# Cross attention: scores and values as three products of rounded parts

### Which function is being tuned?

```python
XA_HEADS = 4
XA_HEAD_DIM = D_MODEL // XA_HEADS          # 1024 // 4

def memory_cross_attention(h, mem_n, w_q, w_kv, w_o):
    B, S, _ = h.shape
    q = (h @ w_q).reshape(B, S, XA_HEADS, XA_HEAD_DIM)
    kv = (mem_n @ w_kv).reshape(B, mem_n.shape[1], 2, XA_HEADS, XA_HEAD_DIM)
    k, v = kv[:, :, 0], kv[:, :, 1]
    s = jnp.einsum('bthd,bmhd->bhtm', q, k).astype(jnp.float32) * (XA_HEAD_DIM ** -0.5)
    p = jax.nn.softmax(s, axis=-1).astype(v.dtype)
    o = jnp.einsum('bhtm,bmhd->bthd', p, v).reshape(B, S, D_MODEL)
    return o @ w_o
```

### What was edited?

The scores of all eight heads (four in each layer) and the values of five (heads 0 and 2 of both layers, head 3 of layer 1) are computed as three products of rounded high and low parts. ScalarE writes the high parts of keys, queries, values and transposed weights; GpSimd subtracts to get the low parts of keys and values, VectorE those of queries and weights. The parts live in slots of ASH, ASL, HNH and HNL. In each iteration VectorE does the subtractions of `dve_xa_low` ahead of the block's eviction, and ScalarE makes the copy of the next query right after that of a head's transposed weights.

```diff
@@ -2506,6 +2506,12 @@
         QX = carve(2, 2, T2)
         SX = carve(2, 2, T2)
         PX = carve(2, 2, T2)
+        KXH, KXL = ASH[:, 4:6, 0:T2], ASL[:, 4:6, 0:T2]
+        QXH, QXL = ASH[:, 6:8, 0:T2], ASL[:, 6:8, 0:T2]
+        VALUES = {0: (ASH[:, 0:2, 0:T2], ASL[:, 0:2, 0:T2]), 2: (HNH[:, 0:2, 0:T2], HNL[:, 0:2, 0:T2]),
+                  3: (HNH[:, 4:6, 0:T2], HNL[:, 4:6, 0:T2])}
+        WEIGHTS = {0: (ASH[:, 2:4, 0:T2], ASL[:, 2:4, 0:T2]), 2: (HNH[:, 2:4, 0:T2], HNL[:, 2:4, 0:T2]),
+                   3: (HNH[:, 6:8, 0:T2], HNL[:, 6:8, 0:T2])}
         xs_, xmx, xsc, xex, xrc, xnm = (sig("xa_scores"), sig("xa_max"), sig("xa_max_scaled"), sig("xa_exp"),
                                         sig("xa_recip"), sig("xa_normed"))
         xt, xp, xov = sig("xa_transposed"), sig("xa_copied"), sig("xa_out_ps")
@@ -2514,6 +2520,12 @@
             c = [(h, n - 2 * h - 2) for h in range(4) if 0 <= n - 2 * h - 2 <= 2]
             return c[::-1] if n == 8 else c
 
+        def xa_split(l, h):
+            return h in (0, 2) or h == 3 and l == 1
+
+        def xa_free(l, h):
+            return use[AT["mlo", 0, 7] if l == 0 else AT["sbo", 0, 7]] if h < 2 else use[AT[f"xq{l}", 0, 7]]
+
         def xa_fill(l, n):
             return [("v", 0, 3)] if l == 0 and n == 9 else []
 
@@ -2521,26 +2533,45 @@
         def pe_xa_core(q, l, h, k):
             s = h % 2
             if k == 0:
-                q.wait_ge(*evd[AT[f"xq{l}", 0, 2 * h + 1]])
+                q.wait_ge(*al[f"xq{l}", h])
+                q.wait_ge(*added[f"xk{l}", h])
                 if h:
                     q.wait_ge(*xex[l, h - 1, 1])
                 else:
                     q.wait_ge(*eva[AT[f"xkv{l}", 0, 13 if l == 0 else 15]])
                 for i in range(2):
+                    o, tok = banks[3][:, 256 * i:256 * i + 256], slice(128 * i, 128 * i + 128)
                     for k2 in range(2):
-                        t = q.matmul(banks[3][:, 256 * i:256 * i + 256], QX[:, s, k2, 128 * i:128 * i + 128],
-                                     KM[:, 2 * h + k2, :], k2 == 0, k2 == 1)
+                        q.matmul(o, QXH[:, k2, tok], KXH[:, k2, :], k2 == 0, False)
+                        q.matmul(o, QXH[:, k2, tok], KXL[:, k2, :], False, False)
+                        t = q.matmul(o, QXL[:, k2, tok], KXH[:, k2, :], False, k2 == 1)
                 t.then_inc(*xs_(l, h))
             elif k == 1:
                 q.wait_ge(*xnm[l, h])
                 if h:
                     q.wait_ge(*xp[l, h - 1])
+                    if xa_split(l, h - 1):
+                        q.wait_ge(*al[f"xp{l}", h - 1])
                 for j in range(2):
                     for i in range(2):
                         t = q.transpose(banks[5][:, 256 * j + 128 * i:256 * j + 128 * i + 128],
                                         SX[:, s, i, 128 * j:128 * j + 128], cc("ident"))
                 t.then_inc(*xt(l, h))
             else:
+                if xa_split(l, h):
+                    (vh, vl), (ph, pl) = VALUES[h], WEIGHTS[h]
+                    q.wait_ge(*al[f"xp{l}", h])
+                    q.wait_ge(*added[f"xv{l}", h])
+                    if h:
+                        q.wait_ge(*al[f"xa{l}", h - 1])
+                    for c in range(2):
+                        o, dims = banks[6][:, 256 * c:256 * c + 256], slice(128 * c, 128 * c + 128)
+                        for j in range(2):
+                            q.matmul(o, vh[:, j, dims], ph[:, j, :], j == 0, False)
+                            q.matmul(o, vh[:, j, dims], pl[:, j, :], False, False)
+                            t = q.matmul(o, vl[:, j, dims], ph[:, j, :], False, j == 1)
+                    t.then_inc(*xov(l, h))
+                    return
                 q.wait_ge(*xp[l, h])
                 q.wait_ge(*eva[AT[f"xkv{l}", 0, 9 + 2 * h]])
                 if h:
@@ -2585,6 +2616,37 @@
             pe_post_norm(q, f"xo{l}", rms[key])
 
 
+        def act_xa_query(q, l, h):
+            q.wait_ge(*evd[AT[f"xq{l}", 0, 2 * h + 1]])
+            if h:
+                q.wait_ge(*xs_[l, h - 1])
+            else:
+                q.wait_ge(*xa_free(l, 0))
+            q.activation(QXH, QX[:, h % 2], ACT.Copy).then_inc(*ah(f"xq{l}", h))
+
+        def act_xa_keys(q, l, h):
+            q.wait_ge(*eva[AT[f"xkv{l}", 0, 2 * h + 1]])
+            if h:
+                q.wait_ge(*xs_[l, h - 1])
+            else:
+                q.wait_ge(*xa_free(l, 0))
+            q.activation(KXH, KM[:, 2 * h:2 * h + 2, :], ACT.Copy).then_inc(*ah(f"xk{l}", h))
+
+        def act_xa_values(q, l, h):
+            q.wait_ge(*eva[AT[f"xkv{l}", 0, 9 + 2 * h]])
+            q.wait_ge(*xa_free(l, h))
+            q.activation(VALUES[h][0], VM[:, :, 256 * h:256 * h + 256], ACT.Copy).then_inc(*ah(f"xv{l}", h))
+
+        def act_xa_high(q, l, n):
+            if n in (0, 3, 5, 7):
+                act_xa_keys(q, l, n // 2)
+            elif n == 2:
+                act_xa_values(q, l, 0)
+            elif n == 8:
+                for h in (2, 3):
+                    if xa_split(l, h):
+                        act_xa_values(q, l, h)
+
         def act_xa_core(q, l, h, k):
             s = h % 2
             M = MX2[:, 8 * s:8 * s + 8]
@@ -2599,7 +2661,14 @@
                 q.wait_ge(*xt[l, h])
                 if h > 1:
                     q.wait_ge(*xov[l, h - 2])
-                q.activation(PX[:, s].rearrange("p j q -> p (j q)"), banks[5][:, :], ACT.Copy).then_inc(*xp(l, h))
+                if xa_split(l, h):
+                    q.wait_ge(*xa_free(l, h))
+                    q.activation(WEIGHTS[h][0], banks[5][:, :].rearrange("p (j q) -> p j q", j=2),
+                                 ACT.Copy).then_inc(*xp(l, h))
+                else:
+                    q.activation(PX[:, s].rearrange("p j q -> p (j q)"), banks[5][:, :], ACT.Copy).then_inc(*xp(l, h))
+                if h < 3:
+                    act_xa_query(q, l, h + 1)
             else:
                 act_part(q, f"xa{l}", h, ASH[:, 2 * h:2 * h + 2, 0:T2],
                          banks[6][:, :].rearrange("p (c q) -> p c q", c=2),
@@ -2630,13 +2699,17 @@
                 act_block(q, f"xq{l}", 0, m, T2)
                 if m == 0:
                     act_table(q, key, row(RST, T2), T2, 1024, evd[AT[LAST[key]]])
+                act_xa_high(q, l, m)
                 for h, k in xa_cores(m):
                     act_xa_core(q, l, h, k)
+                if m == 1:
+                    act_xa_query(q, l, 0)
                 if l and 2 < m:
                     act_old(q, m - 3)
             for n in range(8, 11):
                 for f in xa_fill(l, n):
                     act_fill(q, *f)
+                act_xa_high(q, l, n)
                 for h, k in xa_cores(n):
                     act_xa_core(q, l, h, k)
                 if l:
@@ -2644,6 +2717,20 @@
             act_post(q, f"xo{l}")
             act_post_norm(q, f"xo{l}")
 
+
+        def dve_xa_low(q, l, n):
+            if n % 2 or n < 2:
+                return
+            h = n // 2 - 2
+            if n > 2 and xa_split(l, h):
+                ph, pl = WEIGHTS[h]
+                q.wait_ge(*xp[l, h])
+                q.tt(pl, banks[5][:, :].rearrange("p (j q) -> p j q", j=2), ph.bitcast(F32),
+                     ALU.subtract).then_inc(*al(f"xp{l}", h))
+            if n < 10:
+                h = n // 2 - 1
+                q.wait_ge(*ah[f"xq{l}", h])
+                q.tt(QXL, QX[:, h % 2], QXH.bitcast(F32), ALU.subtract).then_inc(*al(f"xq{l}", h))
 
         def dve_xa_core(q, l, h, k):
             s = h % 2
@@ -2677,10 +2764,11 @@
                         dve_split(q, i + 1)
                     dve_newton(q, key, R, SUMS[:, 0:T2], 1024, rough[key])
                     q.wait_ge(*rms[key])
+                dve_xa_low(q, l, m)
                 h, k2 = divmod(m, 2)
                 q.wait_ge(*use[i])
                 if h > 1:
-                    q.wait_ge(*xs_[l, h - 2])
+                    q.wait_ge(*al[f"xq{l}", h - 2])
                 q.tt(QX[:, h % 2, k2, :], b, R, ALU.mult).then_inc(*evd(i))
                 if m == 7:
                     dve_split(q, i)
@@ -2695,6 +2783,7 @@
             for n in range(8, 11):
                 for f in xa_fill(l, n):
                     dve_fill(q, *f)
+                dve_xa_low(q, l, n)
                 for h, k in xa_cores(n):
                     dve_xa_core(q, l, h, k)
                 if l:
@@ -2703,6 +2792,24 @@
             dve_post_norm(q, f"xo{l}")
 
         def pool_cross(q, l):
+            def keys(h):
+                q.wait_ge(*ah[f"xk{l}", h])
+                q.tt(KXL, KM[:, 2 * h:2 * h + 2, :], KXH.bitcast(F32), ALU.subtract).then_inc(*added(f"xk{l}", h))
+
+            def values(h):
+                q.wait_ge(*ah[f"xv{l}", h])
+                q.tt(VALUES[h][1], VM[:, :, 256 * h:256 * h + 256], VALUES[h][0].bitcast(F32),
+                     ALU.subtract).then_inc(*added(f"xv{l}", h))
+
```

(9 more changed lines are left out.)

### What did one profiled run look like?

How to read it: one execution, slowest core, us unless ns; L and a number is a source line. 1 busy time by engine, 2 the same in 40 slices (tenths; PEclk the granted TensorE clock), 3 DMA queues, 4 the chain that set the end, 5 groups by cost and what they waited for, 6 DMA issues and landing times.

```text
span 1618.2 us, 31575 instructions
## 1 busy us (share of the span) xinstructions
PE 1596.0 (99%) x12654; PEld 1539.5 (95%) x12654; DVE 1148.4 (71%) x1955; ACT 962.8 (60%) x1753; POOL 343.3 (21%) x315
## 2 busy tenths in 40 slices
PE   7999999999999999999999999999999999999998
PEld 7999999999998899999999999999999999999997
DVE  7999987554578765556776757766688867785665
ACT  7788876544465665554766646544466765664444
POOL 0212123234432323336211201001240111100000
PEclk9999999999999999999999999999999999999999
DMA  6544445555534356555545535555564444345553
GB/s 218 175 159 140 163 133 169 181 170 171 181 102 120 119 184 193 187 179 192 156 144 170 173 118 170 174 181 178 171 196 157 144 132 156 128 160 189 182 189 118
DMA packets 76833, 263.78 MB, mean 163 GB/s; under 512 B 8544, under 2 KB 12048, under 8 KB 76560
## 3 DMA queue, kind: packets, MB, share of 16 engines
q1 hardware_dynamic: 76688, 261.77, 50.3%
HBM read 260.63 MB, written 1.10 MB: 162 GB/s over the span
## 4 chain that ended last, share of the span: by engine, by line
PE 87%; DVE 5%; ACT 3%; issue 3%; POOL 2%; DMA 0%; DVEq 0%; SPq 0%; POOLq 0%; ACTq 0%
PE pb L157 85%; DVE WL L176 2%; PE pb L160 1%; POOL X L176 1%; DVE SCR L188 1%; DVE TMP L188 1%; POOL SQ L176 1%; ACT WH L166 1%; ACT SCR L167 1%; DVE SCR L176 0%; ACT HNH L166 0%; ACT SQ L166 0%; ACT SCR L166 0%; POOL SCR L176 0%; DMA RAW<-in_w_wv 0%
## 5 line engine op out<-in xcount | busy, mean ns | idle before, releaser
L176 DVE TENSOR_TENSOR WL<-RAW,WH 128x1024 fp32r<-128x1024 f32 (+4 forms) x504 | 598.4, 1192 | 9.2 <-ACT WH L166 8.9
L166 ACT ACTIVATE WH<-RAW 128x1024 fp32r<-128x1024 f32 (+4 forms) x504 | 504.9, 1004 | 135.9 <-PE pb L157 133.2
L157 PE MATMUL pb<-HNH,WH 128*128 128x256 f32 (+1 forms) x1992 | 576.5, 289 | 1.5 <-issue 1.1
L157 PE MATMUL pb<-HNH,WL 128*128 128x256 f32 (+1 forms) x1992 | 564.7, 283 | 0.0
L157 PE MATMUL pb<-HNL,WH 128*128 128x256 f32 (+1 forms) x1992 | 564.3, 283 | 0.0
L157 PE MATMUL pb<-ASH,WH 128*128 128x256 f32 (+2 forms) x1392 | 401.2, 288 | 2.8 <-DVE WL L176 2.5
L157 PE MATMUL pb<-ASH,WL 128*128 128x256 f32 (+2 forms) x1392 | 395.7, 284 | 0.0
L157 PE MATMUL pb<-ASL,WH 128*128 128x256 f32 (+2 forms) x1392 | 394.9, 284 | 0.0
L157 PEld LDWEIGHTS pb<-HNH,WH 128*128 128x128 f32 x1992 | 375.7, 189 | 7.2 <-issue 3.2
L157 PEld LDWEIGHTS pb<-HNL,WH 128*128 128x128 f32 x1992 | 374.8, 188 | 2.0
L157 PEld LDWEIGHTS pb<-HNH,WL 128*128 128x128 f32 x1992 | 376.1, 189 | 0.0
(11 more groups left out here) (173 smaller groups left out, 1864.7 us busy)
## 6 DMA issues: line engine op xcount, KB each, us to landing
RAW<-in_w_gu SPq DMA_DIRECT2D x88, 512.0 KB, 4.1
RAW<-in_w_up SPq DMA_DIRECT2D x64, 512.0 KB, 3.5
RAW<-in_w_down SPq DMA_DIRECT2D x64, 512.0 KB, 3.5
RAW<-in_w_ssd SPq DMA_DIRECT2D x48, 512.0 KB, 3.5
RAW<-in_w_xkv SPq DMA_DIRECT2D x32, 512.0 KB, 4.2
RAW<-in_w_mlin SPq DMA_DIRECT2D x24, 512.0 KB, 3.7
RAW<-in_w_sbqkv SPq DMA_DIRECT2D x24, 512.0 KB, 3.5
RAW<-in_w_fd SPq DMA_DIRECT2D x22, 512.0 KB, 3.5
```

The costliest lines, as they stand in the source:

```text
L157: return self.eng.matmul(o, l, r, start=start, stop=stop, skip_group_check=skip) if self.eng else Nothing()
L166: return self.eng.activation(o, i, f, bias=bias, scale=scale)
L176: return self.eng.tensor_tensor(o, a, b, op) if self.eng else Nothing()
```

### What were the times without the change?

| what | value |
|---|---|
| median of 3 runs | 1620.47 us (1620.05 to 1620.61) |
| profiled execution | 1619.94 us, span 1618.2 us |
| TensorE matmul busy | 1596.0 us, 99% |
| VectorE busy | 1148.4 us, 71% |
| ScalarE busy | 962.8 us, 60% |
| GpSimd busy | 343.3 us, 21% |
| mean granted TensorE clock | 0.998 |
| 925 to 965 us (inside cross attention, layer 0) | PE 39.56, DVE 24.55, ACT 18.68, POOL 0.53 us busy of 40 |
| 1375 to 1410 us (inside cross attention, layer 1) | PE 34.49, DVE 24.29, ACT 20.30, POOL 3.69 us busy of 35 |

### Did it help?

New time over old: 1.010, so slower.

The changed kernel took 1636.84 us (median of four runs, 1635.24 to 1637.98) against 1620.45 us before (1620.05 to 1620.61): slower, at a ratio of 1.010 with a 95% interval of 1.0088 to 1.0112. The profiled execution took 1635.24 us, with a span of 1633.5 us, 15.3 us more than the span before.

What follows compares the result with a forecast made beforehand. The prediction took TensorE as the limit in both cross-attention stages: 13.3 us of added idle against 3.6 us saved, about 9.5 us slower, giving 1630 us, range 1624 to 1636.

Steps and rivals of the forecast that it cites:

- The saving of 3.6 us: Cross attention, both layers: 52 full-precision products at 0.41 us become three rounded ones at 0.35, saving TensorE some 3.6 us.
- The kind and place of the waits: Cross-attention heads: TensorE idles while rounding copies and subtractions, in fixed engine order, delay scores; about 5 us at worst.
- three smaller places: First head of layer 0, third and last of layer 1: smaller TensorE waits, together about 2.2 us.
- the 13.3 us of idle: Both cross-attention stages: all predicted TensorE waits for prepared operands together, set against 3.6 us saved.
- The way to the other side: Both stages: subtractions slip in during blocks everywhere, only the saving is left, 1617 us; faster by over 0.2%: 0.06.

### Why the direction was right and the size too small

**Main cause.** The kernel got 16.4 us slower because TensorE, busy 99% of the time before, now waits 16.8 us longer for low parts. They are not late for want of engine time: VectorE was busy 71% of the span and ScalarE 60%, as before. About half of the waiting comes from the fixed order in which these two work: the copy and the subtraction stand behind weight splits and other parts, and after the last projection block there is nothing left for TensorE to do meanwhile. With the same instructions in another order (the query's and weights' low parts right after the eviction; below, the reordered kernel) the kernel took 1628.37 us, 8.5 less, and the weight loads' waits for low parts fell from 17.3 to 8.5 us. What is left there is the copy and the subtraction themselves between a query's eviction and its scores, at the last heads with GpSimd beside the subtraction. With all that follows the last block put back to full precision the kernel took 1625.52 us, 11.3 less; with the products alone and no copies or subtractions it took 1616.74 us.

**The saving of 3.6 us: right, if by a loose sum.** It was worked out as 52 products at 0.07 us; from its own figures, 0.41 and 0.35 us, a product saves 0.06, or 3.1 us in all. The products alone made the kernel 3.45 us faster.

**The kind and place of the waits: right in the main.** The prediction put about 5 us at the last head of layer 1 and 2.7 at that of layer 0, 1.7 each at the first and second heads of layer 1, and 2.2 at three smaller places. TensorE's matmuls waited 6.48, 2.61, 2.31, 1.28 and, at two of the smaller places, 1.23 and 0.81 us; at the third, the third head of layer 1, only the weight load waited, 0.40 us, and the second head of layer 0, not in the list, waited 0.49. The sum is 15.2 us, not 13.3.

**The step that failed: the 13.3 us of idle as the whole cost.** 1630 us was forecast, in a range of 1624 to 1636, and 1636.84 came. In place of 13.3 us of idle the profile shows 16.8 us more of waiting and 1.6 us at half clock. (13.3 less the 3.6 saved is 9.7, not 9.5; that changes little.) Three terms were mis-sized or missing:

- The last head of layer 1 was priced with durations of a quiet VectorE. Its weight split took 2.28 us and its query's low part 1.15 us while GpSimd subtracted beside it, and 1.21 and 0.67 us when GpSimd's subtractions for the values were held back; the wait then fell from 6.48 to 4.95 us, about the forecast 5. The page SBUF — State Buffer of the Trainium skill says, under "Who interferes with whom", that a VectorE instruction with two SBUF inputs contends with a GpSimd instruction that reads SBUF. The trace agrees: the subtraction with one input in PSUM took 0.68 us with GpSimd beside it and 0.68 us with GpSimd held back.
- Each wait costs more than its idle time on the matmul row: the weight loads waited 17.3 us where the matmuls show 15.2, about 0.2 us more at each of seven places, 0.40 at the third head of layer 1 and 0.2 that was there before.
- TensorE came out of the long wait at half clock, granted 0.50, which cost 1.6 us more. The page TensorE: Matmul & The Clock Gate of the Trainium skill says, under "What's actually happening", that an idle array is gated to 1.2 GHz and goes back to 2.4 GHz when busy. The granted clock of 0.50 at the end of the idle stretch, and 1.00 from 1404 us on, agree with that.

The sum closes in the two stages. Between the same weight products ahead of and behind them, the profiled execution is 3.3 us longer in layer 0 and 11.4 in layer 1, 14.7 us in all; 16.8 us more waiting, 1.6 us of slow clock and 3.9 us saved (what the kernel with the products alone saves there) make 14.5. The other 0.6 of the 15.3 us between the spans lie outside of cross attention.

The median of the runs is 1.6 us above the profiled run, and they scatter over 2.7 us, where those before scattered over 0.6. The runs' mean granted clocks go along with their times: 0.996 in the run of 1635.24 us, 0.995 in that of 1636.18, 0.994 in those of 1637.49 and 1637.98. A drop of 0.002 over 1635 us is some 3 us of TensorE's time (an estimate), enough for the scatter. So slow stretches that come in one execution and not in another are the likely cause; as one run alone was profiled, where they lay in the others is not shown.

**The way to the other side** was that the subtractions slip in among the blocks everywhere, for 1617 us. That price was right (1616.74 us with none of them), but the condition was not met, and the reordered kernel did not meet it either: it still waits 1.92 and 2.31 us at the last heads and 0.89 and 1.97 at the first.

### What carries over to other kernels?

When an engine at 99% is given cheaper work that needs operands prepared by others, price each preparation from the moment its input exists to the moment its consumer could start, along the program order of every engine it passes, and look first at the places where the consumer has no other work left. Before giving up such a change, move the preparation ahead of work that isn't due yet: here that alone took back 8.5 of 16.4 us, though it left the kernel 8.2 us slower than before. Price it with durations from rows where the neighbouring engines are as busy as they will be.

### What did the hardware show that was not expected?

- The granted clock stayed at 1.00 while TensorE was idle from 1394 to 1397 us, fell to 0.50 there, and stayed so for 3.7 us after the work had begun again at 1400.32. With GpSimd's subtractions for the values held back the wait was 4.95 us instead of 6.48, but the slow stretch covered more products, up to 1405.8, so a wait shorter by 1.5 us gave back 0.8.
- The length of a wait alone did not tell whether the clock fell. After 2.61 us at the last head of layer 0 the products of the changed kernel came every 0.12 us at a granted clock of 1.00; with GpSimd's subtractions for the values held back the wait there was again 2.61 us, and the products came every 0.21 us at 0.50. At the first head of layer 1 a wait of 2.31 us in the changed kernel was followed by 1.00, and one of 1.97 us in the reordered kernel by 0.50.
- The clock can fall when TensorE is already busy again: in the reordered kernel the products after the wait of 1.92 us in layer 0 began at 959.64 us and came every 0.12 us until the granted clock fell to 0.50 at 961.0.
- GpSimd's subtraction of 128x512 took 1.28 us at its shortest and up to 2.24 us beside VectorE in the changed kernel, and VectorE's weight split up to 2.28 us instead of 1.21. The rows look like taking turns: at the last head of layer 1 in the reordered kernel GpSimd's subtraction, begun at 1392.72 us, took 1.27 us, no longer than alone, while VectorE's, begun at 1393.13, took 1.41 us instead of 0.67 and ended 0.55 us after GpSimd's.
